# A transformer step in split float32r: low parts of weight tiles against a PSUM copy, a third sum and the centring on VectorE, operand transfers in pieces

### What is the reference?

```python
def layer_tail(x, ret_o, ret_gate, swa_o, w_out, ln_mix_g, ln_mix_b,
               w_ffn_gate, w_ffn_up, w_ffn_down, ln_ffn_g, ln_ffn_b):
    ...
    h = layer_norm(ALPHA * x + mixed @ w_out, ln_mix_g, ln_mix_b)
    f = (jax.nn.silu(h @ w_ffn_gate) * (h @ w_ffn_up)) @ w_ffn_down
    return layer_norm(ALPHA * h + f, ln_ffn_g, ln_ffn_b)
```

### Which lines change?

- `z_last_sum` on VectorE takes the place of L2144 for tiles 0 to 355; GpSimd's `z_sum(..., last=False)` has two instructions there. From tile 356 on GpSimd makes all three, as before.
- `z_high` also copies four of the seven high parts (128x512) to the free bank, `zh_ps`, for tiles 0 to 354 and for those that the groups 0 to 5 prepare. It waits for the low part of the tile before. `z_low` then has two instructions: 128x384 from SBUF, and 128x512 with the high parts in PSUM.
- All 16 centrings are on VectorE and read the mean in `A[:, 0:2]` instead of SBUF. TensorE waits for all of them before its first tile, which writes that bank.
- `f_keep` and `from_kept` move from ScalarE's queue to SP's, in 8 pieces of 252 KB each, between the weight loads: `f_keep` behind weights 12 to 15 and 0 to 3, one each; `from_kept` behind the weights 8 to 23 of a group, one or two each, and for the first group behind the down tiles of pair 21 and the group's first six weights. The waits in front of them move to SP too.

```diff
+        zh_ps = A[:, 3, :].rearrange("p (q c) -> p q c", q=4)
...
+            def gate_up(i, col, tail=False, head=False):
                 for t in range(2 * KS):
                     w = w_gate if t < KS else w_up
                     z_piece(i * (2 * KS) + t, t % Z_SLOTS, w[t % KS * 256:(t % KS + 1) * 256, bass.ds(col, 256)])
+                    if tail and t < 4:
+                        f_keep(i - 2, t + 4)
+                    if head and t >= 12:
+                        if t == 12:
+                            sp_.wait_ge(f_lo, i)
+                        f_keep(i - 1, t - 12)
...
+            def group(g, other=None, ring_in=None, own=False):
+                n0 = g * (8 * GROUP) + N_GROUP
+                parts = 0
+                for s in range(8 * GROUP):
+                    z_down(n0 + s, s % Z_SLOTS, g * GROUP + s % GROUP, s // GROUP)
+                    if own and s < 6:
+                        from_kept(half_a[2], 1, s + 2, ring_a)
+                    if other is not None and s >= 8:
+                        if s == 8:
+                            sp_.wait_ge(z_used, n0)
...
+                        for _ in range(2 - s % 2):
+                            from_kept(other[parts // PIECES], g * GROUP + (GROUP - 1 + parts // PIECES), parts % PIECES, ring_in)
+                            parts += 1
...
             for k in range(KS):
                 pe.wait_ge(h_lo, k + 1)
+                if k == 0:
+                    pe.wait_ge(centred, KT)
...
-            def z_high(n, slot):
+            def z_high(n, slot, through_psum=True):
                 act.wait_ge(z_ready, n + 1)
...
                 act.copy(zh[:, slot], zr[:, slot, 0:7, :]).then_inc(z_hi, 1)
+                if through_psum:
+                    act.wait_ge(z_hi, n + 1)
+                    if not isinstance(n, int) or n:
+                        act.wait_ge(z_lo, n)
+                    act.copy(zh_ps, f32(zh[:, slot, 0:4, :])).then_inc(z_hi_ps, 1)
...
-            def z_low(n, slot):
+            def z_low(n, slot, ps=None):
                 dve.wait_ge(z_hi, n + 1)
...
+                dve.tensor_tensor(zl[:, slot, 4:7, :], zr[:, slot, 4:7, :], f32(zh[:, slot, 4:7, :]), ALU.subtract)
+                dve.wait_ge(z_hi_ps, ps + 1)
+                dve.tensor_tensor(zl[:, slot, 0:4, :], zr[:, slot, 0:4, :], zh_ps, ALU.subtract).then_inc(z_lo, 1)
+
+            def z_last_sum(n, slot):
+                dve.wait_ge(z_sums, n + 1)
+                dve.tensor_tensor(zr[:, slot, 2, :], zr[:, slot, 4, :], zr[:, slot, 0, :], ALU.subtract).then_inc(z_ready, 1)
+
+            def centre(r):
+                dve.tensor_tensor(halves(yb[:, r, :]), halves(yb[:, r, :]), A[:, 0:2, 0:NL], ALU.subtract).then_inc(centred, 1)
...
                     if not first or t >= 5:
-                        z_low(i * (2 * KS) + (t + 3), (t + 3) % Z_SLOTS)
+                        z_last_sum(i * (2 * KS) + (t + 4), t % Z_SLOTS)
+                        z_low(i * (2 * KS) + (t + 3), (t + 3) % Z_SLOTS, i * (2 * KS) + (t + 3))
...
-                    if not last or s + 3 < 8 * GROUP:
-                        z_low(n0 + (s + 3), (s + 3) % Z_SLOTS)
+                        z_low(n0 + (s + 3), (s + 3) % Z_SLOTS, n0 + (s - 5))
...
-                pool.wait_ge(z_sums, n + 1)
-                pool.tensor_tensor(q[:, 2, :], q[:, 4, :], q[:, 0, :], ALU.subtract).then_inc(z_ready, 1)
+                if last:
+                    pool.wait_ge(z_sums, n + 1)
+                    pool.tensor_tensor(q[:, 2, :], q[:, 4, :], q[:, 0, :], ALU.subtract).then_inc(z_ready, 1)
```

More of the change, by code:

```diff
@@ L591, in _ @@
                     h_keep(k + Z_SLOTS)
-            with sp_.Fori(1, PAIRS - 1) as i:
-                gate_up(i, i * 256 + 256)
-            gate_up(PAIRS - 1, 256)
+            gate_up(1, 512, head=True)
+            with sp_.Fori(2, PAIRS - 1) as i:
+                gate_up(i, i * 256 + 256, tail=True, head=True)
+            gate_up(PAIRS - 1, 256, tail=True)
             for mp in range(8):
                 z_down(N_FIRST + mp, mp % Z_SLOTS, PAIRS - 1, mp)
-            with sp_.Fori(0, GROUPS) as g:
-                for s in range(8 * GROUP):
-                    z_down(g * (8 * GROUP) + (N_GROUP + s), s % Z_SLOTS, g * GROUP + s % GROUP, s // GROUP)
+                if mp == 2:
+                    sp_.wait_ge(f_out, 16 * PIECES * (PAIRS - 2))
+                    sp_.wait_ge(z_used, N_FIRST - 5)
+                if 2 <= mp < 6:
+                    for part in range(2):
+                        from_kept(half_a[0], 0, 2 * (mp - 2) + part, ring_a)
+                if mp == 6:
+                    sp_.wait_ge(z_used, N_FIRST - 3)
+                if mp >= 6:
+                    from_kept(half_a[2], 1, mp - 6, ring_a)
+            group(0, half_b, ring_b, own=True)
+            with sp_.Fori(0, (GROUPS - 3) // 2) as gg:
+                group(gg * 2 + 1, half_a, ring_a)
+                group(gg * 2 + 2, half_b, ring_b)
+            group(GROUPS - 2, half_a, ring_a)
+            group(GROUPS - 1)
             for tt, (t0, n) in enumerate(TT):
@@ L1412, in gate_up @@
                             f_high(i - 1, fq)
-                        if t == 6 and not last:
-                            f_keep(i - 1)
                     if t == 9:
@@ L1417, in gate_up @@
                         act.activation(sg[:, :, :], sg[:, :, :], ACT.Silu).then_inc(sg_ready, 1)
[L1418 to L1422, removed]
             gate_up(0, first=True)
-            with act.Fori(1, PAIRS - 1) as i:
+            with act.Fori(1, PAIRS) as i:
                 gate_up(i)
-            gate_up(PAIRS - 1, last=True)
             for mp in range(8):
-                z_high(N_FIRST + mp + 3, (mp + 3) % Z_SLOTS)
+                z_high(N_FIRST + mp + 3, (mp + 3) % Z_SLOTS, through_psum=False)
                 for n, m in ((1, 1), (3, 6), (6, 5)):
@@ L1819, in _ @@
             centre(1)
+            centre(2)
             dve.wait_ge(dev_ready, 1)
@@ L1833, in _ @@
                     dve.tensor_tensor(ln_t[:, o, :], yb[:, r, :], rstd[:, :], ALU.mult).then_inc(normed, 1)
-                if j + 2 < KS:
-                    centre(j + 2)
-                z_low(j, j % Z_SLOTS)
+                    for _ in range(2 - o):
+                        if ahead < KT:
+                            centre(ahead)
+                            ahead += 1
+                z_last_sum(j + 1, (j + 1) % Z_SLOTS)
+                z_low(j, j % Z_SLOTS, j)
                 if j:
@@ L2135, in _, with z_sum @@
             pool.wait_ge(squares_done, KT)
-            def z_sum(n, slot, landed):
+            def z_sum(n, slot, landed, last=True):
                 q = zr[:, slot]
```

85 lines of the change are left out of this document (38 added, 47 removed).

### Where does the old version spend its time?

How to read it: one execution, slowest core, us unless ns; L and a number is a source line. 1 busy time by engine, 2 the same in 40 slices (tenths; PEclk the granted TensorE clock), 3 DMA queues, 4 the chain that set the end, 5 groups by cost and what they waited for, 6 DMA issues and landing times.

```text
span 2842.9 us, 51406 instructions
## 1 busy us (share of the span) xinstructions
PE 2595.6 (91%) x18345; PEld 2502.5 (88%) x18345; DVE 1578.3 (56%) x2325; ACT 976.2 (34%) x1444; POOL 1828.3 (64%) x2044
## 2 busy tenths in 40 slices
PE   6999999999999994799999999999999899999982
PEld 5999999998878894799999899999989799999982
DVE  6334343434665456655555555555555666777776
ACT  4222222223443223434343333434333432333332
POOL 4102020202431178999999999999999887777784
PEclk9999999999999997899999999999999999999996
DMA  5223231322222221343343434334343376555522
GB/s 165 79 66 118 61 120 57 117 72 79 57 55 72 69 76 63 97 133 121 110 146 115 139 118 138 115 117 140 113 143 115 131 214 194 180 177 181 183 68 96
DMA packets 286336, 327.78 MB, mean 115 GB/s; under 512 B 15872, under 2 KB 272336, under 8 KB 279648
## 3 DMA queue, kind: packets, MB, share of 16 engines
q1 hardware_dynamic: 270096, 208.72, 24.8%
q10 hardware_dynamic: 6448, 87.43, 8.3%
q0 software_dynamic: 9664, 29.80, 3.7%
HBM read 265.00 MB, written 61.34 MB: 115 GB/s over the span
## 4 chain that ended last, share of the span: by engine, by line
POOL 47%; PE 35%; issue 8%; DVE 6%; ACT 2%; DMA 1%; POOLq 1%; ACTq 0%; DVEq 0%; SPq 0%
PE G L624 18%; POOL zr L2142 15%; POOL zr L2140 12%; POOL zr L2144 11%; PE G L640 7%; PE G L1005 2%; PE A L733 2%; POOL fz L2173 1%; PE A L1005 1%; POOL fz L2181 1%; PE A L753 1%; POOL fz L2178 1%; DMA zr<-in_w_ffn_down 1%; ACT lg L1231 1%; POOL sg L2173 1%
## 5 line engine op out<-in xcount | busy, mean ns | idle before, releaser
L1806 DVE TENSOR_TENSOR zl<-zr,zh 128x896 fp32r<-128x896 f32 x528 | 647.4, 1235 | 602.2 <-ACT zh L1354 591.9
L1354 ACT CAST zh<-zr 128x896 fp32r<-128x896 f32 x528 | 499.3, 946 | 882.7 <-POOL zr L2144 772.1
L1005 PE MATMUL G<-hq,zh 128*128 128x288 f32 x2816 | 604.3, 308 | 112.9 <-ACT s L1384 50.5
L1005 PEld LDWEIGHTS G<-hq,zh 128*128 128x128 f32 x2816 | 467.6, 196 | 127.3 <-ACT s L1384 55.3
L2142 POOL TENSOR_TENSOR zr<-zr 128x256 f32<-128x256 f32 x528 | 475.6, 901 | 41.4
L2144 POOL TENSOR_TENSOR zr<-zr 128x128 f32<-128x128 f32 x528 | 442.2, 837 | 41.4
L1005 PE MATMUL A<-hq,zh 128*128 128x288 f32 x2112 | 442.6, 301 | 0.0
L1005 PE MATMUL G<-hq,zl 128*128 128x288 f32 x1408 | 428.2, 304 | 0.0
L2140 POOL TENSOR_TENSOR zr<-zr 128x128 f32<-128x128 f32 x528 | 373.8, 708 | 78.3 <-DMA zr<-in_w_ffn_down 78.2
L1482 DVE TENSOR_TENSOR wl<-raw,wh 128x512 fp32r<-128x512 f32 x200 | 165.0, 829 | 461.8 <-ACT wh L1103 461.5
L1005 PEld LDWEIGHTS A<-hq,zh 128*128 128x128 f32 x2112 | 352.9, 196 | 0.4
(11 more groups left out here) (304 smaller groups left out, 4229.7 us busy)
## 6 DMA issues: line engine op xcount, KB each, us to landing
zr<-in_w_ffn_gate SPq DMA_DIRECT2D x176, 256.0 KB, 2.8
zr<-in_w_ffn_up SPq DMA_DIRECT2D x176, 256.0 KB, 2.8
zr<-in_w_ffn_down SPq DMA_DIRECT2D x176, 256.0 KB, 3.0
raw<-in_w_in SPq DMA_DIRECT2D x168, 256.0 KB, 2.9
f_kept<-fq ACTq DMA_DIRECT2D x20, 2016.0 KB, 7.5
ring_a<-f_kept ACTq DMA_DIRECT2D x11, 2016.0 KB, 8.7
ring_b<-f_kept ACTq DMA_DIRECT2D x9, 2016.0 KB, 8.4
raw<-in_w_out SPq DMA_DIRECT2D x64, 256.0 KB, 2.7
```

Of the source, the lines that this page charges most:

```text
L1005: mm = pe.matmul(pbank(m), w[:, slot, W_OF[m], :], x[:, half, X_OF[m], :], start=first and one, stop=last and w is zl)
L1354: act.copy(zh[:, slot], zr[:, slot, 0:7, :]).then_inc(z_hi, 1)
L1806: dve.tensor_tensor(zl[:, slot], zr[:, slot, 0:7, :], f32(zh[:, slot]), ALU.subtract).then_inc(z_lo, 1)
```

### How long did it take before?

| | us |
|---|---|
| median of three runs | 2843.01 |
| the profiled execution | 2844.51 |
| its span, first to last instruction | 2842.9 |
| mean granted TensorE clock | 0.951 |
| busy: TensorE matmuls | 2595.6 |
| busy: GpSimd | 1828.3 |
| busy: VectorE | 1578.3 |
| busy: ScalarE | 976.2 |
| start of tile 8 | 1175.5 |
| start of tile 352 | 2238.9 |
| start of tile 360 | 2275.1 |

### What was predicted before the run?

GpSimd's three sums on the weight tiles, stopped by VectorE's two-SBUF instructions, bound the kernel. Start 3, gate and up 95, pair 21 6, groups 5, tail 0: 109 us off 2844.5, 2735.5 profiled, 2734 median; range 2706 to 2788.

### Did it help?

Change in run time: -4.1%.

The changed kernel takes 2728.4 us in the median (2723.65 to 2733.01, 4 runs), the kernel before 2843.68 us (2838.22 to 2850.0, 4 runs) beside it: ratio 0.9594, 95% interval 0.9568 to 0.962. That is 115 us less; forecast were 109, at 2734 us. The profiled execution took 2723.65 us, its span is 2722.1 us.

What follows compares the result with a forecast made beforehand.

Steps and rivals of the forecast that it cites:

- Gate and up: Gate and up products: TensorE becomes the bound, 100 us less 5 for small new stalls, 95 us saved.
- today's stalls included: GpSimd in gate and up: 13.8 of 46.9 us per pair go; the 33.1 that stay still contain the old stalls.
- The start: Start-up before gate and up: 3 us lost once, later steps about 8.5 us; tile 7 some 3 us earlier (0 to 10).
- Pair 21: Pair 21's down tiles: GpSimd's 7.9 us weight wait goes, some 3 back for ring_a's last piece; net 6 (0 to 10).
- Groups 0 to 5: Groups, mainly in and behind the first: 21 us over TensorE's pace, same bytes move; 5 us saved (-10 to 15).
- Last group and tail: Last group and tail: they keep their form, 0 us saved.
- (b): Gate and up: a PSUM operand frees nothing, TensorE stays the bound and only slack goes; 2740 us, chance 0.07.
- (c): Weight ring becomes the bound, slower than before once landings take 6.1 us; at 7.0, 2950 us; chance 0.06.
- (a): Gate and up: port or VectorE stay the bound, 46.5 us per pair, 64 saved there; 2765 us, chance 0.15.
- (d): Block ends: stalls at bank 5 and the combining reads eat nearly all, 4.5 us per pair; 2840 us, chance 0.04.
- The last 18 tiles: The last 18 weight tiles, with transposes among them: 76.5 us, about 20 over 2.80 per tile.
- The high end: Upper end of the whole kernel's range: port or VectorE still the bound, with 20 us lost in the groups, 2788 us.

Runs made afterwards that it cites:

- third_back: The changed kernel with GpSimd making all three sums again, the PSUM copy kept: 2719.49 us, ratio 0.9557.
- no_psum_copy: The changed kernel with the low part again one 128x896 instruction from SBUF and no copy to PSUM, third sum still on VectorE: 2770.71 us, ratio 0.9762.
- half_from_sbuf: The changed kernel with the 128x512 low part reading the high parts from SBUF, the PSUM copy still made and waited for: 2796.62 us, ratio 0.9847.
- pool_order: The changed kernel with GpSimd, in the start, taking the next tile's first two sums before h's sum of this one: 2722.32 us, ratio 0.9576.
- neither_part: The changed kernel without the PSUM copy and the moved third sum; centrings on VectorE and transfers in pieces stay: 2821.63 us, ratio 0.9938.
- whole_transfers: The changed kernel with the f_kept stores and loads whole (2016 KB) and on ScalarE's queue again: 2742.14 us, ratio 0.9651.

### Why was the prediction right, and where it was not?

**What bounds the kernel.** Right. GpSimd's sums, lengthened by VectorE's two-SBUF instructions, set the pace, and TensorE's own pace was the next bound; it was reached to the last microsecond (99% forecast, 100.00 seen).

**Gate and up: -95 forecast, -100.7 measured.** I had kept 5 us for new stalls; there are none. The prediction doesn't say what the 100 us are made of. Over the stage TensorE was idle for 64 us in the kernel before (1000.38 busy of 1064.0). The clock stood at 0.50 for 65 us of it, in 16 stretches, which is at most 32 of the other 37; they came back with the stops gone.

**Which edit pays.** Here the prediction's working was wrong although its sum was right. It took 13.8 us per pair off GpSimd for the moved sum and none for the PSUM operand ("today's stalls included"). third_back shows the reverse: with the operand in PSUM and the sum on GpSimd, 9 us of stall per pair go and TensorE is at its pace. The moved sum alone brings 58 of the 101 us (no_psum_copy), and on top of the PSUM copy nothing. The operand and the moved sum are each a way to the same bound, and only the first gets there by itself.

**Durations.** The copy to PSUM: 0.62 taken, 591 ns measured, 499 times. The low part against PSUM: 0.72 and 680 ns. The one of three tiles: 0.56 is its undisturbed length; its mean is 689. The third sum: 0.28 is undisturbed, its mean 506 ns, 80% more, and that was mis-sized, I think because I charged the port's contention to GpSimd alone. So VectorE is at 77%, not 74, and GpSimd at 65, not 74, since its stalls went as well. ScalarE: 63 against 65. By the Trainium skill, VectorE: DVE Perf Modes, cycle table, the PSUM source should have cost more than the SBUF one; the 512 elements took 680 ns from PSUM where half_from_sbuf's undisturbed ones took the same 0.68.

**The start: -3 forecast, +1.9 measured.** The step of the sum that failed. I added up a step as one chain of VectorE's and ScalarE's work, 9.7 and later 8.5 us. The first three steps took 9.1, the later ones 10.35 to 11.9. The chain left out the edit's own wait: VectorE's third sum waits for GpSimd, whose sums for the next tile stand behind h's sum. I had asked what is queued behind that wait in gate and up, and not in the start. pool_order and third_back, which end it in different ways, each give 5 to 6 us back. The centrings themselves were sized right: neither_part and third_back, which have them without the third sum's move, gain 3.3 and 3.4 us. TensorE's new wait for all of them ended at 1124.15 us. Tile 7 began at 1165.98 where the earlier trace rows has 1167.29, but counted from the copy of the mean it is 5.0 us later (86.7 against 81.7).

**Pair 21: -6 forecast, -4.0 measured.** The wait for ring_a's last piece was there, 2.16 us, for 3 forecast: that piece was issued at 2163.14 and pieces land after some 3.1. The wait of 7.9 us went, as forecast, and comes back as 10.3 without the pieces. But the gain isn't the pieces': without them and with the rest (whole_transfers) 31.3 us, with them and without the rest (neither_part) 30.3, before 34.8. What shortens the stage in whole_transfers stays open.

**Groups 0 to 5: -5 forecast, -12.6 measured.** Mis-sized, within its bounds (15). "The same bytes move there" was true and beside the point: in the groups GpSimd's longest wait for a 256 KB weight is 5.1 us, 6.7 in the kernel before and 7.9 in whole_transfers. There those waits are three stops of TensorE, with what the clock loses behind them. That a weight stands behind 2016 KB is the likely reason; the order on the transfer engines isn't in the views.

**Last group and tail:** 0 forecast, +0.9 measured, and TensorE's wait for the final additions is the same 5.2 us.

**The rivals.** (b) is refuted: the PSUM operand frees 9 us per pair. (c) didn't happen: landings of gate weights 3.6 us and of up weights 2.9, far from 6.1. (a) and (d) didn't either, but (d)'s place is what opens as soon as the operand is back in SBUF (half_from_sbuf, +64 us in gate and up). I had given (a) four times the chance of (d); of the two, (d)'s mechanism was the nearer in this variant and in no_psum_copy. Nothing in the changed kernel has (a)'s 46.5 us per pair: GpSimd has 29.

**Two sums.** The last 18 tiles are 76.5 us, 26 over 2.80 each and not about 20; nothing rests on it. The high end, 2788, is (a)'s 2765 with 20 us lost, which gives 2785, or 2790 if the 5 forecast for the groups go too.

**How much of an instruction the port takes.** I had read the earlier trace rows as 0.73 of 1.17 us. That was a misreading: GpSimd's instruction began 0.30 us after VectorE's and ended 0.32 after its end, so it was stopped for all of the rest. pool_order has it once more, GpSimd, then VectorE:

```profile
1140.11 2.47 POOL L2188 TENSOR_TENSOR zr<-zr 128x128 f32<-128x128 f32 x1
...
1140.00 2.26 DVE L1867 TENSOR_TENSOR hq<-hz,hq 128x2016 fp32r<-128x2016 f32 x1 [0.78 <-ACT hq L1422]
```

VectorE ends at 1142.26, GpSimd 0.32 later, for a sum that takes 0.46 alone. The Trainium skill, SBUF — State Buffer, Who interferes with whom, describes the port pair as an exclusive lock; the trace agrees, in length too. That this didn't bring rival (a) is, as I read it, because the lock costs by the length of the instructions that still take it, and the long one was cut to 384 elements.

### What carries over to other kernels?

Where two engines stop each other, take the operand that makes them share out of the longest instruction before moving work from one to the other: here it shortened both, and its two new waits (ScalarE's for the low part before, 69 us in the stage, and VectorE's for the copy) cost TensorE nothing. They do once the low parts get longer, as half_from_sbuf shows. A wait that an edit adds has to be walked through every stage that issues it, with what is queued behind it on the waiting engine and ahead of it on the releasing one; busy shares don't show it. Where big transfers run beside a ring of small ones, try them in pieces of the ring's size between its own: here that gave 13 us in the groups, though the runs don't part the size from the queue.

### What did the runs show of the hardware?

- The lock works both ways. In the changed kernel a low part of 384 elements, 0.55 us by itself, takes 1.81 us because it began 0.04 us after a GpSimd instruction of 1.43 us (VectorE, then GpSimd):

```profile
1508.88 1.81 DVE L1842 TENSOR_TENSOR zl<-zr,zh 128x384 fp32r<-128x384 f32 x1
...
1508.84 1.43 POOL L2215 TENSOR_TENSOR fz<-fz,s 128x576 f32<-128x576 f32 x1 [1.64 <-DVE fz L1903]
```

- Stops of TensorE of 1 to 2 us can cost as much again in the granted clock: two of 0.96 and 0.77 us in half_from_sbuf are followed by 3.4 us at 0.50, which is 1.7 us lost. Over gate and up the kernel before has 64 us idle and 65 us at 0.50, half_from_sbuf 38 and 34. It isn't bound to happen: no_psum_copy has 33 us idle in 21 stops and 7 us at 0.50. The idle time and half of the low stretches leave some 5, 9 and 7 us of what the three kernels lost unaccounted for.
- ScalarE writes 128x512 to PSUM in 591 ns, slightly less than the 621 ns within SBUF of the earlier trace rows, whose source and target types differ, so that the gap isn't the bank's alone.
